# Sum of squares on TensorE during the load of x, in an eight-core fp32 decoder trunk

## What was changed

All eight chunks of x get a place (three in tensors that are filled later), so SyncE no longer waits between them. The constants and positions are issued from ScalarE's queue, and weight block K1 goes ahead of chunk 6. Two buffers hold the squares. TensorE adds each chunk's squares over channels as they come, in a bank that accumulates over the eight chunks; the adds of GpSimd and VectorE are gone. VectorE's angle operations are put between its low parts. The pieces of `spread` go between projections 2, 3, 4 and 5. ScalarE loads the square root's table before anything else. High part 3 of the weights moves into the loop over pieces, low part 3 (GpSimd) behind two `rotate`.

```diff
-        x = [places[:, k % XSLOTS * SEQ:(k % XSLOTS + 1) * SEQ] for k in range(KC)]
+        x = [places[:, k * SEQ:(k + 1) * SEQ] for k in range(XSLOTS)]
...
+        x += [keep.cos[:], keep.sin[:], deep.rearrange("p a b -> p (a b)")[:, 0:SEQ]]
...
-        slots = [keep.cos[:], keep.sin[:], keep.g.rearrange("p k n -> p (k n)")[:, 0:SEQ], w.raw[NRAW - 1][:]]
-        squares = [rstd[:]] + [slots[(k - 1) % len(slots)] for k in range(1, KC)]
+        squares = [rstd[:], keep.g.rearrange("p k n -> p (k n)")[:, 0:SEQ]]
...
                 for k in range(KC):
-                    if k >= XSLOTS:
-                        for s in (s_hhi, s_hlo, s_sq, s_hq):
-                            sp.wait_ge(s, k - XSLOTS + 1)
+                    if k == KC - 2:
+                        w.load(sp, K1)
                     sp.dma_start(x[k], a.xk[k * P:(k + 1) * P, :]).then_inc(s_x[k], 16)
-                    if k == 2:
-                        sp.dma_start(keep.consts[:], a.consts).then_inc(s_consts, 16)
-                        for r in range(RES):
-                            sp.dma_start(pos_i[32 * r:32 * r + 32, :], a.pos[r, :].partition_broadcast(32)).then_inc(s_pos, 16)
-                for i in range(1, NRAW):
-                    if i == NRAW - 1:
-                        sp.wait_ge(s_last, LAST_ADDS)
+                for i in (Q2, K0, Q1, V0, Q0, V1):
                     w.load(sp, i)
...
                 def first_keys():
                     pe.wait_ge(w.s_lo, 1)
+                    pe.wait_ge(s_const, 1)
                     for k in range(KC):
...
-                def sum_squares():
-                    pe.wait_ge(s_const, 2)
-                    pe.wait_ge(s_last, LAST_ADDS)
+                        if k > 0:
+                            sum_squares(k - 1)
+                    sum_squares(KC - 1)
+
+                def sum_squares(k):
+                    pe.wait_ge(s_sq, k + 1)
                     for r in range(RES):
-                        last = pe.matmul(bank_o[32 * r:32 * r + 32, 0:NL], keep.ones[:, 0:32], rstd[:, r * NL:(r + 1) * NL], start=True, stop=True)
+                        last = pe.matmul(bank_o[32 * r:32 * r + 32, 0:NL], keep.ones[:, 0:32], squares[k % 2][:, r * NL:(r + 1) * NL],
+                                         start=k == 0, stop=k == KC - 1)
                     last.then_inc(s_sum, 1)
...
                         project(hp, 2)
+                        spread(0)
+                        spread(1)
                         project(hp, 3)
+                        spread(2)
+                        spread(3)
                         project(hp, 4)
-                        sum_squares()
-                        project(hp, 5)
-                        for piece in range(len(PIECES)):
-                            spread(piece)
-                        for c in range(6, CV):
+                        spread(4)
+                        spread(5)
+                        for c in range(5, CV):
                             project(hp, c)
...
+                act.dma_start(keep.consts[:], a.consts).then_inc(s_consts, 16)
+                for r in range(RES):
+                    act.dma_start(pos_i[32 * r:32 * r + 32, :], a.pos[r, :].partition_broadcast(32)).then_inc(s_pos, 16)
+                act.wait_ge(s_const, 1)
+                act.activation(warm[:], keep.ones[:, 0:1], ACT.Sqrt)
                 w.act_hi(act, 0)
                 act.wait_ge(s_gain, 16)
                 for k in range(KC + LAG):
+                    if k == KC - 1:
+                        w.act_hi(act, 1)
                     if k < KC:
                         act.wait_ge(s_x[k], 16)
                         act.activation(h[0][:, k, :], x[k], ACT.Copy, scale=chan[:, PRE0, k:k + 1]).then_inc(s_hhi, 1)
                     if k >= LAG:
                         i = k - LAG
-                        if i == KC - LAG:
-                            w.act_hi(act, 1)
-                        wait(act, s_add, i - len(slots))
-                        act.activation(squares[i], x[i], ACT.Square).then_inc(s_sq, 1)
-                w.act_hi(act, 2)
+                        wait(act, s_sum, i - 1)
+                        act.activation(squares[i % 2], x[i], ACT.Square).then_inc(s_sq, 1)
...
-                act.activation(warm[:], keep.consts[:, 3:4], ACT.Sqrt)
-                act.wait_ge(s_sum, 1)
+                act.wait_ge(s_sum, KC)
...
-                w.act_hi(act, 3)
+                w.act_hi(act, 2)
+                act.wait_ge(s_hlo, KC)
+                act.wait_ge(s_hq, KC)
                 for piece, (_, to, half) in enumerate(PIECES):
+                    if piece == 4:
+                        w.act_hi(act, 3)
                     act.wait_ge(s_spread, piece + 1)
...
-                    if k in (3, 5):
-                        add_square((k - 1) // 2)
-                w.lo_part(pool, 1)
-                for i in range(3, POOL_ADDS + 1):
-                    add_square(i)
-                for n in (2, 3):
+                for n in (1, 2):
                     w.lo_part(pool, n)
...
-                            if j == 2 and before:
+                            if j == 2:
                                 w.lo_part(pool, n + 3)
...
+                low_part(0)
                 dve.wait_ge(s_pos, 16 * RES)
                 dve.wait_ge(s_consts, 16)
...
-                for n, k in enumerate(range(POOL_ADDS + 2, KC)):
-                    dve.wait_ge(s_sq, k + 1)
-                    wait(dve, s_last, n)
-                    dve.tensor_tensor(squares[k], squares[k - 1], squares[k], ALU.add).then_inc(s_last, 1)
-                dve.wait_ge(s_add, POOL_ADDS)
-                dve.wait_ge(s_last, LAST_ADDS - 1)
-                dve.tensor_tensor(rstd[:], rstd[:], squares[KC - 1], ALU.add).then_inc(s_last, 1)
```

More of the change, by code:

```diff
@@ L323, in attention @@
         s_sq = m.sem("squared")
-        s_add = m.sem("squares_added")
-        s_last = m.sem("last_squares_added")
         s_sum = m.sem("squares_summed")
@@ L579, in spread @@
                     if piece == 0:
+                        pe.wait_ge(s_const, 2)
                         pe.wait_ge(s_tab, 1)
@@ L883, in _ @@
                                  keep.ident.rearrange("p (r i) -> p r i", r=RES).unsqueeze(2).broadcast_to([P, RES, 4, 32])).then_inc(s_const, 1)
-                def add_square(i):
-                    pool.wait_ge(s_sq, i + 1)
-                    wait(pool, s_add, i - 1)
-                    pool.tensor_tensor(rstd[:], rstd[:], squares[i], ALU.add).then_inc(s_add, 1)
                 pool.wait_ge(s_gain, 16)
@@ L1034, in _, with low_part @@
                 dve.wait_ge(s_gain, 16)
-                for k in range(KC):
+                def low_part(k):
                     gain = chan[:, PRE0, k:k + 1]
@@ L1044, in _ @@
                 link(dve.tensor_scalar(angle, angle, keep.consts[:, 0:1], None, ALU.mult), 0)
+                low_part(1)
                 for i in range(2):
@@ L1048, in _ @@
                     link(dve.tensor_scalar(turns[i], turns[i], ROUND, None, ALU.add))
+                low_part(2)
                 for i in range(2):
@@ L1052, in _ @@
                 for n, part in enumerate((PI_A, PI_B, PI_C)):
+                    low_part(3 + n)
                     for i in range(2):
@@ L1056, in _ @@
                     link(dve.tensor_scalar(table[i], table[i], float(i * np.pi / 2), PI_IN, ALU.add, ALU.min))
+                low_part(6)
                 for i in range(2):
                     link(dve.tensor_scalar(table[i], table[i], -PI_IN, None, ALU.max))
-                for n, k in enumerate(range(POOL_ADDS + 2, KC)):
-                    dve.wait_ge(s_sq, k + 1)
-                    wait(dve, s_last, n)
-                    dve.tensor_tensor(squares[k], squares[k - 1], squares[k], ALU.add).then_inc(s_last, 1)
-                dve.wait_ge(s_add, POOL_ADDS)
-                dve.wait_ge(s_last, LAST_ADDS - 1)
-                dve.tensor_tensor(rstd[:], rstd[:], squares[KC - 1], ALU.add).then_inc(s_last, 1)
+                low_part(7)
                 dve.wait_ge(s_std, 1)
```

2 lines of the change are left out of this document (removed).

## The computation

```python
def _rmsnorm(x, g):
    y = x * lax.rsqrt(jnp.mean(x * x, axis=-1, keepdims=True) + RMS_EPS)
    return y * g

cos, sin = _rope_tables(positions)          # cos and sin of positions * inv_freq
h = _rmsnorm(x, pre_norm_g[0])
proj = h @ w_in                             # q, k, v for three dilated groups, and a gate z
q = _apply_rope(q, cos, sin); k = _apply_rope(k, cos, sin)
# three dilated sliding-window attentions, mixed by their log-sum-exps, gated by silu(z), times w_out
# then: post-norm, residual, per-layer embedding; layer 1 is a Conformer convolution of the same frame
```

## Baseline

| what | value |
|---|---|
| time, median of 3 runs (lowest to highest) | 681.53 us (680.78 to 685.72) |
| the profiled execution's own time | 682.99 us |
| its span, first to last instruction, slowest core (core 6) | 681.2 us |
| spans of the eight cores | 676.4 to 681.2 us |
| PE busy | 611.3 us, 90% of the span |
| DVE busy | 461.4 us, 68% |
| ACT busy | 273.6 us, 40% |
| POOL busy | 252.4 us, 37% |
| DMA | 84.64 MB, mean 124 GB/s |

### Its profile

The page is one execution under the profiler, slowest core; times in us unless marked ns, Lnnn a source line. Parts: engine busy times, 40 slices in busy tenths (PEclk is TensorE's granted clock), DMA queues, the critical chain, the costliest instruction groups (busy, mean ns, idle before and its releaser), DMA issues. The chain is left out here.

```text
span 681.2 us, 12144 instructions; the slowest of 8 cores (676.4 to 681.2 us)
## 1 busy us (share of the span) xinstructions
PE 611.3 (90%) x4596; PEld 572.0 (84%) x4596; DVE 461.4 (68%) x955; ACT 273.6 (40%) x683; POOL 252.4 (37%) x249
## 2 busy tenths in 40 slices
PE   3788599989989999999999999987799989898888
PEld 2677488988988989889889889987788989898888
DVE  3878856868868768768768768662855243699723
ACT  5545131433433433333333343335355042589741
POOL 3835424616616616517517517300000010199210
PEclk9779779999999999999999999999899999899999
DMA  7826101311311411411401401413356776477671
GB/s 208 254 78 215 62 1 62 119 70 63 120 68 62 137 50 63 149 38 64 159 28 63 161 26 63 156 31 125 119 171 203 245 270 214 133 244 219 182 248 32
DMA packets 24778, 84.64 MB, mean 124 GB/s; under 512 B 3056, under 2 KB 4752, under 8 KB 24592
## 3 DMA queue, kind: packets, MB, share of 16 engines
q1 hardware_dynamic: 24720, 83.86, 37.9%
HBM read 83.33 MB, written 0.52 MB: 123 GB/s over the span
## 5 line engine op out<-in xcount | busy, mean ns | idle before, releaser
L145 PE MATMUL all_bank_p<-layer_h_hi,all_w_hi 128*128 128x336 f32 (+2 forms) x480 | 166.4, 347 | 15.1 <-DVE layer_h_lo L1038 15.1
L146 PE MATMUL all_bank_p<-layer_h_lo,all_w_hi 128*128 128x336 f32 (+2 forms) x480 | 161.6, 337 | 0.0
L147 PE MATMUL all_bank_p<-layer_h_hi,all_w_lo 128*128 128x336 f32 (+2 forms) x480 | 161.6, 337 | 0.0
L193 POOL TENSOR_TENSOR all_w_lo<-all_w_raw,all_w_hi 128x1024 fp32r<-128x1024 f32 x39 | 92.9, 2383 | 152.1 <-ACT all_w_hi L187 152.1
L145 PEld LDWEIGHTS all_bank_p<-layer_h_hi,all_w_hi 128*128 128x128 f32 x480 | 92.2, 192 | 22.2 <-issue 15.4
L147 PEld LDWEIGHTS all_bank_p<-layer_h_hi,all_w_lo 128*128 128x128 f32 x480 | 91.9, 191 | 6.2
L146 PEld LDWEIGHTS all_bank_p<-layer_h_lo,all_w_hi 128*128 128x128 f32 x480 | 92.3, 192 | 5.3
L768 ACT ACTIVATE at_x_or_values_and_prob<-all_bank_t,at_rstd_of_keys 128x80 f32<-128x80 f32 (+1 forms) x128 | 31.0, 325 | 128.2 <-PE all_bank_t L532 128.2
L936 DVE TENSOR_TENSOR at_rope_parts_or_mixed<-all_bank_p,all_sin 64x160 f32<-64x160 f32 (+3 forms) x120 | 69.7, 581 | 1.6
L933 DVE TENSOR_TENSOR at_rope_parts_or_mixed<-all_bank_p,all_cos 128x160 f32<-128x160 f32 (+3 forms) x60 | 35.2, 586 | 49.6 <-PE all_bank_p L147 36.3
L756 ACT ACTIVATE at_x_or_values_and_prob<-at_x_or_values_and_prob,at_bias 80x712 f32<-80x712 f32 x32 | 28.5, 891 | 84.4 <-DVE at_bias L996 84.4
(11 more groups left out here) (243 smaller groups left out, 1230.0 us busy)
## 6 DMA issues: line engine op xcount, KB each, us to landing
all_w_raw<-w SPq DMA_DIRECT2D x136, 512.0 KB, 4.4
at_x_or_values_and_prob<-xk SPq DMA_DIRECT2D x8, 512.0 KB, 7.4
all_w_raw<-xt SPq DMA_DIRECT2D x8, 512.0 KB, 3.6
ta_pp_weights<-pw SPq DMA_DIRECT2D x1, 1024.0 KB, 7.3
all_h_queries<-xq SPq DMA_DIRECT2D x1, 640.0 KB, 9.0
all_cos<-pw SPq DMA_DIRECT2D x1, 512.0 KB, 7.0
all_sin<-pw SPq DMA_DIRECT2D x1, 512.0 KB, 7.6
result<-ta_result SPq DMA_DIRECT2D x8, 64.0 KB, 1.5
```

Of the source, the lines that this page charges most:

```text
L145: pe.matmul(out, lhs[0], rhs[0], start=first, stop=False)
L146: pe.matmul(out, lhs[0], rhs[1], start=False, stop=False)
L147: return pe.matmul(out, lhs[1], rhs[0], start=False, stop=last)
L193: eng.tensor_tensor(self.lo[n % NW][:], self.raw[SPLIT[n] % NRAW][:], f(self.hi[n % NW][:]), ALU.subtract).then_inc(self.s_lo, 1)
```

## Forecast, written ahead of the run

The start chain (squares' sum, tables, VectorE's rotations, first scores) was taken to set the end: sum at 31.0, tables 34.4, rotations 37.1 and 42.6, scores 65.7 instead of 79.92, so 681.53 - 14.2 = 667.3 us; range 661 to 674.5.

## On the chip

Change in run time: -1.5%.

The changed kernel takes 671.95 us (median of 4 runs, 671.42 to 672.24), the one before 681.66 us in the same comparison (680.78 to 685.72). The ratio is 0.9845, with a 95% interval from 0.9805 to 0.9885: the medians differ by 9.7 us, 1.4%, and the ratio by 1.5%. I had forecast 667.3, a gain of 14.2.

A forecast was written before the change was run, and what follows sets the result against it.

The forecast's parts named there:

- What bounds the start: Before the first scores: squares summed (46.5), tables (49.98), VectorE's 26.2 us of rotations, scores at 79.92; moving these moves the end.
- TensorE's sums: Among the key matmuls: first sum 1.0 us, seven others 0.6 each, 5.2 in all; with 0.7 for waits, done at 31.0.
- x and the positions: Loads at the start: positions from ScalarE's queue cost zero, 0.6 us at most by bytes; earlier x already in the 31.0.
- Tables and first rotation: After the sum: 3.4 us to the tables (34.4), then 2.7 us to VectorE's first rotation at 37.1 instead of 53.62.
- The new wait before the second rotation: VectorE waits 2.3 us for spread pieces 2 and 3 behind projection 3, bounds 0 and 4; second rotation at 42.6.
- VectorE's chain: Rotations up to the first scores: remaining 23.0 of 26.2 us unchanged, ending at 65.6; GpSimd's low parts ready before TensorE.
- The sum: Total of the steps: first scores at 65.7 instead of 79.92, 14.2 us earlier; 668.8 profiled, 667.3 for the median.
- More is gained: Rival: sums at 0.5, ScalarE's pace the only bound, no second-halves wait; 5.2 us more, 662.1; chance 0.16 (659 to 664).
- no wait for the second halves: Premise of the rival of more gain: VectorE's 2.3 us wait before its second rotation does not occur.
- TensorE's pace: Rival, while x comes: clock stays low, sum at 40.2, 676.5; or half of that or late projections, 672; chance 0.17 (671 to 678).
- The closed loop: Rival: each chunk's operations follow one another, 7.0 us per chunk instead of 2.1, giving 702; chance 0.03.
- Nothing that counts: Rival: tables come earlier, but the first scores wait for something that did not move; 681.5, chance 0.04.

The follow-up runs named there:

- e1: Changed kernel with constants and positions issued by SyncE behind chunk 2 of x again; mean span over all executions 670.0 us (changed kernel 667.8).
- e7: Changed kernel with spread pieces 0 to 3 together, weights' part 3 early, positions on SyncE behind chunk 2, first angles behind low part 2; 0.974 of the kernel before.
- e2: Changed kernel with spread pieces 0 to 3 in one row behind projection 2; mean span over all executions 666.7 us (changed kernel 667.8).
- e3: Changed kernel with high part 3 of the weights right after high part 2 and GpSimd's low part 3 before its first rotation; mean span 666.6 us, all executions.
- e5: Changed kernel with the old adds on GpSimd and VectorE instead of TensorE's sums, spread pieces behind projection 4; 1.005 of the kernel before.
- e9: e7 with GpSimd holding back low parts 5 and 6 of head pair 0 until the queries are done; mean span over all executions 660.5 us.
- e7b: e7 repeated unchanged beside the changed kernel; 0.981 of the kernel before, mean span over all executions 663.4 us.

## Afterwards

### Why the prediction was right, and where it was off

- *What bounds the start.* The chain of sum, tables, VectorE's rotations and first scores held link by link, and 601.3 us from the first scores to the end stayed 601.3 on core 6. That a gain there reaches the end was right.
- *TensorE's sums.* The stretch from the first matmul to the root is 19.6 us in the mean (30.93 - 11.37); I had 19.4 (31.0 - 11.56). One sum was mis-sized, 0.77 us with its tile changes instead of 0.6, over seven sums 1.2 us, and the 0.7 that I had put in for waits covered part of it. From a sum's start to the next matmul it was 0.57, as I had it; what I left out are the 0.08 us before it and the 0.11 us after that next matmul by which the gaps are wider than the plain pitch. The row of the kernel before shows the way out of a sum only. The Trainium skill (TensorEngine Tiling (Array Packing), Key Properties: a change of tiling mode drains the engine) had named such a cost, and the trace agrees with it.
- *x and the positions: the step that failed first.* I took zero for the positions on ScalarE's queue, and 0.6 us at most for their bytes. Over the cores the first matmul came 1.0 us later. On core 6 it was chunk 1 instead: ScalarE began its high part at 12.61, in the kernel before at 11.02, and TensorE waited 0.72 us for it. The sum was done at 32.85 there (32.24 and 0.61), 1.9 us later than the forecast 31.0: 0.1 before the first matmul, 1.3 between it and the first sum (6.44 us, forecast 5.1), and 0.4 from there on. Core 6's throughput in the stretches from 3 to 5 and 5 to 7 us shows the place (length, busy us of each engine, PEclk, DMA share, GB/s), the changed kernel first, then the one before, then the first of the two stretches in e1, with the positions behind chunk 2:

```profile
3.00:5.00 2.00, 0.00 (x0) 0.00 (x0) 0.00 (x0) 1.49 (x2) 0.00 (x0) 1.00 1.22 169
5.00:7.00 2.00, 0.00 (x0) 0.00 (x0) 0.42 (x1) 1.06 (x1) 0.00 (x0) 1.00 0.69 143
```

```profile
3.00:5.00 2.00, 0.00 (x0) 0.00 (x0) 0.00 (x0) 0.67 (x1) 0.00 (x0) 1.00 1.16 250
5.00:7.00 2.00, 0.00 (x0) 0.00 (x0) 1.23 (x1) 0.39 (x1) 0.00 (x0) 1.00 0.73 209
```

```profile
3.00:5.00 2.00, 0.00 (x0) 0.00 (x0) 0.00 (x0) 0.68 (x1) 0.00 (x0) 1.00 0.93 279
```

  With the positions among them the transfers are about as busy and move less. In the mean over the eight cores this holds for the first of the two stretches, from 3 to 5 us: 190 GB/s in the changed kernel and 253 when it was run again, 298 in the kernel before and 296 in e1. From 5 to 7 us the means are alike (199 and 206), so the 143 there is core 6's own. I had priced the 128 KB of the positions by bytes. The changed kernel's page, of core 6, has the constants and positions in a queue of their own (packets, MB, share of 16 engines' span):

```profile
q1 hardware_dynamic: 24384, 83.73, 37.9%
...
q10 hardware_dynamic: 336, 0.13, 0.2%
```

  On six of the eight cores q10's share is 0.1% and on two 0.2%, 0.125% in the mean. Per megabyte that is 0.125 / 0.13 = 1.0% of the engines' time, for q1 37.9 / 83.73 = 0.45%: some twice as much, as far as the rounding allows; q10's packets are of 0.4 KB in the mean, q1's of 3.4. As an estimate, 0.125% of the span of 670 us is 0.8 us, between the 0.6 by bytes and the 1.0 by which x came later. The Trainium skill's rule (DMA: Bandwidth & Descriptors, Issuing engines are not separate DMA queues) was the right one: they interleave. That the constants and positions are what delays x is shown by e1 and e7, which move them back; in the table the first matmul stands at 11.15 to 11.66 in all seven kernels with early positions and at 10.29 to 10.47 in all six without; that the size of their packets makes them dear is argued only, as no run changes that alone.
- *Tables and first rotation.* 3.4 and 2.7 us forecast; 3.5 (the sum's end to the tables' end, 32.85 to 36.36) and 2.87 measured.
- *The new wait before the second rotation.* 2.3 forecast, 2.15 measured; e2 removes it.
- *VectorE's chain: the step that failed second.* I carried its 26.2 us over as they were. For GpSimd's low part 3 I asked only if it would be ready for TensorE. It was, but it ran beside VectorE's queries and cost 2.1 us there (e3 takes it back); 0.6 us were saved at other places of the chain. From the second rotation to the first scores it took 24.6 us on core 6 where I had 23.1.
- *The sum.* VectorE's second rotation came 2.0 us later than forecast (44.64 against 42.6), nearly all of it from the end of the sum, and 1.5 us were lost behind it: together the 3.5 between 65.7 forecast and 69.21 measured. The medians are 4.65 us apart (667.3 and 671.95); the other 1.2 come from the offset that I carried over, as the profiled execution of the kernel before was 1.5 us above its median and that of the changed kernel only 0.3.
- *The rivals.* "More is gained" didn't come; one of its three premises, no wait for the second halves, is made true by e2. TensorE's pace did not stay low: on core 6 a matmul took 0.427 us for the first two chunks and 0.233 from 19.70 on, the third chunk. The profile's granted clock reads 1.00 in both stretches, so no row here shows what changes the pace. The closed loop did not form: the period was 2.17 us, forecast 2.1. "Nothing that counts" did not come either: the first scores moved with the tables.

### What to carry to other kernels

When work moves from two engines to a third, the gain is set by the whole ring of buffers and waits, not by the operation's price: here the same adds held up GpSimd, VectorE and ScalarE by turns (e5), and the other edits together brought no gain while they stayed. When a step is moved on one engine, ask not only who waits for its result but who runs beside it: this cost 2.1 us in the changed kernel (e3), and another 2.6 before the first scores (e9). Small transfers put ahead of large ones at the start are not to be priced by their bytes alone: here 0.6 us by bytes, 1.0 measured.

### What the runs showed that I had not expected

- Two VectorE operations on 256 columns take 0.48 us on core 6 of the changed kernel and 4.81 beside GpSimd's low part and addition of 1024 columns (e5), ten times as much. Two low parts of the queries take 1.58 or 3.72 us (e3 and the changed kernel), two high parts 0.99 or 3.10 (e9 and e7b), the longer time each time beside an operation of GpSimd on 1024 columns that e3 or e9 moves away.
- A first matmul that starts 1 us earlier brought its last sum at most 0.7 us earlier, and in the comparison with the repeated run not at all: the same kind of collision, at the last low part of x, took it back (e7b).
